# Early normed inputs in places of their own, the first projection by weight pieces, and new instruction orders

## The diff under test

- The first five normed inputs get places of their own (xn, and the buffers of Kt, Kh, Qt and gu of round 0); the third input is loaded into E1 and no longer waits for a buffer of the first two. Their transposes take the four banks 4 to 7.
- The first projection (F of round 0) goes piece by piece of the weights over four banks; every other projection waits for the weights piece by piece too.
- All five engines get new orders, in the ramp and in the turns. The zeros for masks are set ahead of the first norm, the resets behind the third; SyncE loads the parameters first and three inputs ahead of the weights.
- ScalarE runs one extra Square (tables) in the ramp.
- POOL issues the y stores of all tiles but the last two right behind its last product on those rows; SyncE issued them before.

Buffer plumbing (waits of round 0, the new semaphores) is cut from the diff.

```diff
...
-        ssx = sbn(2, "ssx", [128, 1])
+        ssx = sbn(4, "ssx", [128, 1])
...
-        xn1 = f2(kk[:])
+        xn_first = [xn[:]] + [f2(t[:]) for t in (Kt[0], Kh[0], Qt[0], gu[0])]
+        def xn_of(x):
+            return xn_first[x] if x < 5 else xn[:]
+        def xin_slot(x):
+            if x == 2:
+                return f2(E1[:]), d_xe, 16
+            k = x if x < 2 else (x - 3) % 2
+            return xin[k][:], d_xin[k], 16 if x < 2 else 16 * ((x - 3) // 2 + 2)
...
-                bk = proj_bank(("xT", i))
+                if xo(i) < 5:
+                    bk = SC + xo(i) % 4
+                    bank_of[("xT", i)] = bk
+                    take(bk)
+                else:
+                    bk = proj_bank(("xT", i))
                 w.wait_ge(d_par, 16)
                 w.wait_ge(g_xn, 3 * (xo(i) + 1))
                 pb = banks[bk][:].bitcast(BF16)
                 for c in range(8):
-                    mm = e.transpose(pb[:, hs(c)], (xn1 if xo(i) == 1 else xn)[:, hs(c)], idb[:])
+                    mm = e.transpose(pb[:, hs(c)], xn_of(xo(i))[:, hs(c)], idb[:])
                 mm.then_inc(t_xT, 1)
                 freed[bk] = (v_hT, xo(i) + 1)
-            def weights_in(g):
-                w.wait_ge(a_cast, 3 * (W_ORDER.index(g) + 1))
-                w.wait_ge(v_cast, 5 * (W_ORDER.index(g) + 1))
+            def piece_in(g, c):
+                w.wait_ge(*cast_of(8 * W_ORDER.index(g) + c))
+            def F_first():
+                bks = [proj_bank(("F0", b)) for b in range(4)]
+                w.wait_ge(v_hT, 2)
+                for c in range(8):
+                    piece_in(G_F, c)
+                    for b in range(4):
+                        col = 512 * G_F + 128 * b
+                        mm = e.matmul(banks[bks[b]][:, 0:256], w_in_sb[:, c, col:col + 128], hT[0][:, c, :],
+                                      start=(c == 0), stop=(c == 7))
+                        if c == 7 and b % 2 == 1:
+                            mm.then_inc(t_F, 1)
+                for b in range(4):
+                    freed[bks[b]] = (a_F, b // 2 + 1)
             def feat(g, r, bp, full, read):
                 bk = proj_bank((g, r, bp))
                 w.wait_ge(v_hT, xo(TILES[r][1]) + 1)
-                weights_in(g)
                 for bl in range(2):
                     col = 512 * g + 128 * (2 * bp + bl)
                     for c in range(8):
+                        piece_in(g, c)
...
-            xT(0), xT(1), F(0, 0), F(0, 1), xT(SI), FS(), Q(0, 0), QS(), Q(0, 1), xT(2), xT(3), F(1, 0), ZA(0, 0), F(1, 1), Q(1, 0), ZA(0, 1), ZAS()
-            ZB(0, 0), Q(1, 1), ZB(0, 1), ZBS(), U(0, 0), U(0, 1), V(0), scores_sample(), US(), V(1), scores(0), V(SI), I(0), I(1), V(2), I(SI)
-            o_u(0), I(2), scores(1), V(3), I(3), prepare(), state(1, 0), o_u(1), mix(0), ZA(1, 0), onT(0), state(1, 1), ZB(1, 0), mix(1), ZB(1, 1)
-            ZA(1, 1), out(0, 0), out(0, 1), xT(4), state(1, 2), U(1, 0), onT(1), U(1, 1), state(1, 3), out(1, 0), out(1, 1), xT(5)
+            xT(0), xT(1), F_first(), xT(SI), FS(), QS(), Q(0, 0), Q(0, 1), xT(2), ZA(0, 0), xT(3), F(1, 0), Q(1, 0), F(1, 1), ZA(0, 1), ZAS(), ZBS()
+            ZB(0, 0), scores_sample(), Q(1, 1), ZB(0, 1), V(0), V(1), U(0, 0), US(), U(0, 1), I(0), scores(0), I(1), V(SI), V(2), I(SI), scores(1)
+            o_u(0), I(2), I(3), V(3), prepare(), state(1, 0), onT(0), mix(0), ZA(1, 0), ZB(1, 0), o_u(1), mix(1), state(1, 1), ZB(1, 1), ZA(1, 1)
+            out(0, 0), onT(1), out(0, 1), state(1, 2), xT(4), U(1, 0), U(1, 1), state(1, 3), out(1, 0), xT(5), out(1, 1)
             for r in range(2, NR - 1):
                 (a, b), (c, d), (n0, n1), s = TILES[r - 1], TILES[r], following(r), SI if r == SQ else None
-                mix(s), o_turn(r), scores(a), F(r, 0), F(r, 1), scores(b), o_u(a), state(r, 0), ZA(r, 0), onT(s), Q(r, 0), out(s, 0), out(s, 1)
-                mix(a), Q(r, 1), onT(a), state(r, 1), o_u(b), ZB(r, 0), ZA(r, 1), mix(b), out(a, 0), out(a, 1), ZB(r, 1), state(r, 2), onT(b)
-                U(r, 0), U(r, 1), xT(n0), V(c), state(r, 3), V(d), I(c), out(b, 0), out(b, 1), xT(n1), I(d)
-            scores(12), F(7, 0), scores(13), o_u(12), F(7, 1), mix(12), Q(7, 0), Q(7, 1), I(14), onT(12), o_u(13), mix(13), out(12, 0), V(14)
-            out(12, 1), V(15), U(7, 0), onT(13), I(15), out(13, 0), out(13, 1), scores(14), U(7, 1), o_u(14), scores(15), ZB(7, 0), ZA(7, 0)
+                o_turn(r), mix(s), F(r, 0), scores(a), F(r, 1), scores(b), o_u(a), state(r, 0), ZA(r, 0), onT(s), Q(r, 0), mix(a), out(s, 0)
+                out(s, 1), Q(r, 1), onT(a), o_u(b), state(r, 1), mix(b), ZA(r, 1), ZB(r, 0), out(a, 0), out(a, 1), ZB(r, 1), onT(b), state(r, 2)
+                U(r, 0), xT(n0), U(r, 1), V(c), state(r, 3), out(b, 0), V(d), I(c), out(b, 1), xT(n1), I(d)
+            scores(12), F(7, 0), o_u(12), scores(13), F(7, 1), Q(7, 0), Q(7, 1), mix(12), I(14), onT(12), o_u(13), mix(13), out(12, 0), V(14)
+            out(12, 1), onT(13), V(15), U(7, 0), I(15), out(13, 0), out(13, 1), scores(14), U(7, 1), o_u(14), scores(15), ZB(7, 0), ZA(7, 0)
...
-                w.wait_ge(d_xin[x % 2], 16 * (x // 2 + 1))
-                if x in (1, 2):
+                buf, landed, count = xin_slot(x)
+                w.wait_ge(landed, count)
+                if 1 <= x < 5:
                     w.wait_ge(a_xsq, x)
-                    w.wait_ge(g_xn, x - 1)
-                elif x >= 3:
+                elif x >= 5:
                     w.wait_ge(t_xT, x)
-                e.activation(f2(szb[:]) if x < 3 else xn[:], xin[x % 2][:], AF.Square, accum_out=ssx[x % 2][:]).then_inc(a_xsq, 1)
+                if x >= 4:
+                    w.wait_ge(g_xn, 3 * (x - 4) + 1)
+                e.activation(f2(szb[:]) if x < 5 else xn[:], buf, AF.Square, accum_out=ssx[x % 4][:]).then_inc(a_xsq, 1)
...
+                if r == 0:
+                    e.activation(Tt[:, 2 * bp, :], psum(("F0", 2 * bp))[:, 0:256], AF.Tanh, scale=0.5)
+                    e.activation(Tt[:, 2 * bp + 1, :], psum(("F0", 2 * bp + 1))[:, 0:256], AF.Tanh, scale=0.5).then_inc(a_F, 1)
+                    return
...
+            def tables():
+                w.wait_ge(g_one, 1)
+                e.activation(rso[0][:], mhalf[:], AF.Square)
             def bounds():
                 w.wait_ge(v_lb, 1)
                 e.activation(lncol[:, :, 1], lncol[:, :, 0], AF.Tanh, scale=0.5).then_inc(a_lb, 1)
-            xsq(0), xsq(1), bounds(), cast(0, 0), cast(0, 1), xsq(SI), F(0, 0), F(0, 1), cast(1, 0), cast(1, 1), FS(), xsq(2), ln(0), cast(2, 0)
-            lnS(), cast(2, 1), QS(), Q(0, 0), Q(0, 1), xsq(3), exps(0), expsS(), cast(3, 0), cast(3, 1), F(1, 0), ZA(0, 0), cast(4, 0), F(1, 1)
-            cast(4, 1), ZA(0, 1), Q(1, 0), ZAS(), cast(5, 0), ln(1), cast(5, 1), ZB(0, 0), Q(1, 1), ZBS(), ZB(0, 1), exps(1), cast(6, 0), U(0, 0)
-            gvv(0), cast(6, 1), cast(7, 0), US(), U(0, 1), gvv(1), cast(7, 1), vh(0), gvv(SI), cast(8, 0), vh(1), vh(SI), cast(8, 1), xsq(4), gvv(2)
-            osq(0), s0c(1, 0), gvv(3), s0c(1, 1), vh(2), spatial_bias(), oq(1, 0), osq(1), ZA(1, 0), s0c(1, 2), vh(3), oq(1, 1), ZB(1, 0), ZA(1, 1)
-            s0c(1, 3), ZB(1, 1), fsq(0), oq(1, 2), U(1, 0), xsq(5), U(1, 1), oq(1, 3), fsc(0)
+            bounds(), xsq(0), xsq(1), cast(0, 0), xsq(SI), cast(0, 1), tables(), xsq(2), F(0, 0), F(0, 1), cast(1, 0), FS(), cast(1, 1), ln(0)
+            xsq(3), cast(2, 0), lnS(), Q(0, 0), cast(2, 1), Q(0, 1), QS(), exps(0), expsS(), cast(3, 0), ZA(0, 0), F(1, 0), cast(3, 1), F(1, 1)
+            cast(4, 0), Q(1, 0), cast(4, 1), ln(1), ZA(0, 1), ZB(0, 0), ZAS(), cast(5, 0), Q(1, 1), ZBS(), cast(5, 1), ZB(0, 1), exps(1), gvv(0)
+            cast(6, 0), gvv(1), cast(6, 1), US(), U(0, 0), vh(0), U(0, 1), xsq(4), cast(7, 0), cast(7, 1), cast(8, 0), gvv(SI), vh(1), gvv(2)
+            cast(8, 1), osq(0), vh(SI), s0c(1, 0), gvv(3), spatial_bias(), s0c(1, 1), oq(1, 0), ZA(1, 0), osq(1), ZB(1, 0), vh(2), oq(1, 1)
+            ZA(1, 1), s0c(1, 2), s0c(1, 3), ZB(1, 1), vh(3), oq(1, 2), fsq(0), xsq(5), U(1, 0), U(1, 1), oq(1, 3), fsc(0)
             for r in range(2, NR - 1):
                 z, (a, b), (c, d) = TILES[r - 2][1], TILES[r - 1], TILES[r]
                 (n0, n1), s = following(r), SI if r == SQ else None
-                fsq(z), osq(s), F(r, 0), fsc(z), F(r, 1), s0c(r, 0), osq(a), oq(r, 0), s0c(r, 1), ln(r), ZA(r, 0), Q(r, 0), xsq(n0), fsq(s), Q(r, 1)
-                osq(b), oq(r, 1), s0c(r, 2), ZB(r, 0), ZA(r, 1), fsc(s), s0c(r, 3), exps(r), ZB(r, 1), oq(r, 2), U(r, 0), fsq(a), U(r, 1), fsc(a)
+                fsq(z), osq(s), fsc(z), F(r, 0), F(r, 1), s0c(r, 0), osq(a), s0c(r, 1), oq(r, 0), ln(r), ZA(r, 0), Q(r, 0), xsq(n0), Q(r, 1), fsq(s)
+                osq(b), oq(r, 1), ZA(r, 1), fsc(s), s0c(r, 2), ZB(r, 0), exps(r), oq(r, 2), ZB(r, 1), U(r, 0), fsq(a), s0c(r, 3), U(r, 1), fsc(a)
                 gvv(c), oq(r, 3), xsq(n1), gvv(d), vh(c), vh(d)
```

(89 more changed lines are left out.)

## The program it belongs to

```python
h = _rms_norm(x, norm_g)
q, f, i, z_a, u, v, z_b = split(h @ w_in)          # 1024 -> 7 x 512
forget = lbr + (1.0 - lbr) * sigmoid(f); k = 1.0 - forget
o_a, s_new = _hgrn2_chunked(silu(q), log(forget), k, i, s0)
o_a = _rms_norm(o_a, hgrn_norm_g) * silu(z_a)
v_n = _layer_norm(gelu(v), sgu_ln_g, sgu_ln_b)
o_b = gelu(u) * _chunk_spatial_mix(v_n, w_s, b_s) * silu(z_b)
y = _rms_norm(x + concat(o_a, o_b) @ w_out, final_norm_g)
```

## Where the time went without the edit

| | |
|---|---|
| time, median of 3 runs | 390.31 us (388.62 to 390.89) |
| the profiled execution: time, and span of its slowest core | 391.2 us, 389.6 us |
| busy, TensorE products | 331.9 us (85%) |
| busy, VectorE / ScalarE / POOL | 269.7 / 261.6 / 212.2 us |
| TensorE busy, 0 to 20 us | 2.40 us |
| TensorE busy, 20 to 60 us | 29.11 us |
| TensorE busy, 60 to 100 us | 35.05 us |
| granted TensorE clock, 40 to 50 us | 0.53 |
| DMA, 0 to 100 us | 25.94 MB, mean 259 GB/s |

### Profiler output for the unedited kernel

One profiled execution on the slowest core, in us unless ns is written; L12 is line 12 of the kernel. 1 busy time (PEld: TensorE's weight loads), 2 busy tenths in 40 slices (PEclk: granted clock), 3 DMA queues, 4 the chain that ended last, 5 costly groups with the idle time before them and its releaser, 6 DMA issues.

```text
span 389.6 us, 8982 instructions; the slowest of 8 cores (382.6 to 389.6 us)
## 1 busy us (share of the span) xinstructions
PE 331.9 (85%) x2808; PEld 235.4 (60%) x2808; DVE 269.7 (69%) x591; ACT 261.6 (67%) x519; POOL 212.2 (54%) x188
## 2 busy tenths in 40 slices
PE   0286398989899899999999999999899999979980
PEld 0165287634676687578657865677648765735840
DVE  0327597769654999679967996667378648775853
ACT  3339969856554697579766976587648983783832
POOL 2512480044272548644865485718982777566773
PEclk9999599989699999999999999999999999989997
DMA  7988999997342536351625153400640043300243
GB/s 198 294 267 217 315 269 259 298 246 218 111 135 83 172 101 215 84 190 56 217 84 190 54 191 108 164 2 3 216 162 3 18 146 108 110 2 1 87 163 129
DMA packets 36913, 57.31 MB, mean 147 GB/s; under 512 B 2818, under 2 KB 20098, under 8 KB 36868
## 3 DMA queue, kind: packets, MB, share of 16 engines
q1 hardware_dynamic: 36868, 56.76, 46.6%
HBM read 42.85 MB, written 13.89 MB: 146 GB/s over the span
## 4 chain that ended last, share of the span: by engine, by line
PE 46%; ACT 13%; DVE 12%; issue 11%; POOL 8%; DMA 7%; SPq 1%; POOLq 0%; DVEq 0%; ACTq 0%
PE bank L326 19%; PE bank L473 11%; PE bank L348 8%; DMA gu<-w_out 3%; DMA idf<-c_idf 3%; ACT Tt L570 2%; DVE Spb L910 2%; ACT L570 2%; DVE t1all L972 2%; PE bank L311 2%; POOL xres L1153 1%; ACT L597 1%; DMA xin<-xp 1%; SPq L1198 1%; ACT on L677 1%
## 5 line engine op out<-in xcount | busy, mean ns | idle before, releaser
L326 PE MATMUL bank<-hT,w_in_sb 128*128 128x256 bf16 x1280 | 152.7, 278 | 8.1 <-DVE w_in_sb L783 6.1
L326 PEld LDWEIGHTS bank<-hT,w_in_sb 128*128 128x128 bf16 x1280 | 125.5, 100 | 27.0 <-issue 9.6
L473 PE MATMUL bank<-w_out_sb,mixT 128*128 128x512 bf16 x272 | 63.0, 385 | 4.4 <-POOL mixT L1182 3.0
L348 PE MATMUL bank<-w_in_sb,hT 128*128 128x512 bf16 x256 | 59.7, 382 | 0.4 <-DVE hT L798 0.3
L473 PEld LDWEIGHTS bank<-w_out_sb,mixT 128*128 128x128 bf16 x272 | 26.5, 99 | 35.3 <-issue 6.4
L1153 POOL TENSOR_TENSOR xres<-xres,gf_bc 128x1024 f32<-128x1024 f32 (+1 forms) x17 | 38.1, 2242 | 13.0 <-ACT xres L725 13.0
L348 PEld LDWEIGHTS bank<-w_in_sb,hT 128*128 128x128 bf16 x256 | 24.3, 99 | 27.9 <-issue 3.5
L1182 POOL TENSOR_TENSOR mixT<-t1all,gu 128x512 bf16<-128x512 bf16 x16 | 20.5, 1281 | 29.9 <-DVE t1all L972 29.6
L996 DVE TENSOR_TENSOR xres<-bank,xres 128x512 f32<-128x512 f32 x34 | 23.1, 685 | 15.7 <-PE bank L473 15.3
L1137 POOL TENSOR_TENSOR rso<-rso,mhalf 128x4 f32<-128x4 f32 x17 | 17.6, 1036 | 28.9 <-DVE rso L947 28.9
L661 ACT ACTIVATE vhat<-gv,vrs 128x512 bf16<-128x512 f32 x16 | 12.4, 807 | 29.7 <-DVE vrs L863 29.7
(11 more groups left out here) (180 smaller groups left out, 716.3 us busy)
## 6 DMA issues: line engine op xcount, KB each, us to landing
xin<-xp SPq DMA_DIRECT2D x16, 512.0 KB, 5.7
xres<-xp SPq DMA_DIRECT2D x16, 512.0 KB, 4.8
yp<-xres SPq DMA_DIRECT2D x14, 512.0 KB, 3.3
xres<-w_in SPq DMA_DIRECT2D x20, 256.0 KB, 7.2
s0buf<-s SPq DMA_DIRECT2D x16, 256.0 KB, 2.9
ss_o<-s0buf SPq DMA_DIRECT2D x16, 256.0 KB, 2.6
mixT<-w_in SPq DMA_DIRECT2D x8, 256.0 KB, 6.6
s0buf<-w_in SPq DMA_DIRECT2D x5, 256.0 KB, 8.3
```

Of the source, the lines that this page charges most:

```text
L326: mm = e.matmul(banks[bk][:, bl * 256:(bl + 1) * 256], w_in_sb[:, c, col:col + 128], hT[r % 2][:, c, :], start=(c == 0), stop=(c == 7))
L348: mm = e.matmul(banks[bk][:], src[:, c, :], w_in_sb[:, c, 512 * g:512 * g + 512], start=(c == 0), stop=(c == 7))
L473: mm = e.matmul(banks[bk][:], mixT[yo(i) % 2][:, c, :], w_out_sb[:, c, 512 * hf:512 * hf + 512], start=(c == 0), stop=(c == 7))
```

## On the chip

New time over old: 1.0502, so slower.

The changed kernel took 409.87 us, median of 4 runs (408.83 to 412.19), against 390.6 us for the kernel before (4 runs, 388.62 to 424.43): a ratio of 1.0502, interval 1.0439 to 1.0565. The ratios leave out slow runs, which took over 1.5% longer than the fastest of their kernel or in which one die was over 1% longer at a lower granted clock, here 424.43 and 412.19 us. The changed kernel is 5% slower, where 385.3 us had been forecast.

A forecast was written before the change was run, and what follows sets the result against it. The prediction held that TensorE sets the end, busy 331.9 of 389.6 us, with the constants' gate limiting the start's gain. It summed 390.3 - 4 - 1.5 + 0.5 = 385.3 us, range 379 to 391.5.

The forecast's parts named there:

- I charge 0.5 us in all: Cost term for 15 y stores issued by POOL: no row prices an issue, POOL has slack, so 0.5 us.
- The way to the other side: POOL's issues delay norm powers and products TensorE awaits, the constants' gate eats the start's gain: 394 us; slower 0.16.
- About 4 us from the start: Gain expected at the end from the new ramp, as the constants' gate passes on only part: about 4 us.
- its new second place there: VectorE's copy of I comes second instead of fifth behind the late constants, freeing TensorE's bank: worth 3 to 4 us.
- 9 us won by 60 us: TensorE time really won in the ramp before 60 us, out of 13.6 us made available: 9 us.
- The 7.68 us wait: TensorE's wait early in the ramp, said to be for POOL's third normed input; counted in the 13.6 us made available.
- 1.5 us from the new orders: Gain from new orders between 250 and 350 us, where TensorE idles 6.6 us: 1.5 us.

## Afterwards

### Why the prediction was wrong

The main causes of the measured 409.87 us are two. In the program it is the y stores on POOL: with the stores put back to SyncE, in SyncE's old order, the changed kernel took 388.66 us, 0.9885 of the kernel before, while the unaltered change took 1.0135 of it in the runs whose cores all had mean clocks of 0.957 or more; 1.0135 / 0.9885 = 1.025, or some 10 us. The rest, 1.0502 / 1.0135 = 1.036 or 14 us, is a granted TensorE clock of 0.81, which began on all eight cores of the profiled run at 67 to 69 us and ended at 229 to 232 us: a profiled run of the same program at mean clocks of 0.957 to 0.970 was 15.0 us shorter, and had all of that lead at 235 us.

- *"I charge 0.5 us in all" for 15 stores on POOL.* This is the step that failed: the price of a store was not read but guessed, and slack was taken from a busy share. POOL is busy for only 54% of the span, yet the small norm operations that later rows wait for stand in POOL's order right behind the store, and the chain that ended last goes through both. A store takes 0.66 us of issue and 0.56 us of waiting for POOL's own product. With nothing changed but the stores the kernel took 412.19 us against 391.99 us, 20 us for 15 stores; a turn with two stores grew by 2.6 us, and POOL's share of the chain that ended last went from 8% to 17%. In the new orders the stores, with SyncE's place for them, still cost some 10 us.
- *The way to the other side* (issues of a microsecond or more delay the norm powers in every turn; 394 us) had the right mechanism for the stores: an issue with its wait takes 1.2 us. The program at an undisturbed clock is at 1.0135 x 390.6 = 396 us, 2 us above that figure. It was given too small a chance. That the start's gain would be lost at the same time did not come: the new start alone won 3.1 us.
- *About 4 us from the start.* Right within the noise. The new start alone took 388.54 us against 391.63 us, 3.1 us less (1.9 to 4.5). The constants land behind all the weights, and VectorE's copy of I, which frees TensorE's bank, stands behind them; its new second place there was to bring 3 to 4 us. With the stores back on SyncE TensorE got that bank at 96.96 us instead of 100.39 us, 3.4 us earlier; in the profiled run of the change the constants themselves came 3.7 us later, and only 0.8 us was left.
- *9 us won by 60 us* was too much. TensorE was busy for 33.8 us by then instead of 31.5 us, since the new order made a wait of 6.00 us for ScalarE. It did not matter: without that wait TensorE stood 5.4 us for the bank behind the constants, and the kernel took 396.5 us. (The 7.68 us wait was for the fifth normed input, not the third as the prediction put it; the change took it away all the same.)
- *1.5 us from the new orders.* Not contradicted: with the stores back on SyncE the ratio is 0.9885, against 0.9917 for the new start alone, with intervals that overlap.
- *The clock* was in no term of the sum. What set it off is not settled. A wait of TensorE with a restart is not enough: a wait of 3.93 us put into the kernel before gave 393.94 us and clocks of 0.956 and more in six runs. The new start alone is not enough in most runs either: one of its six had cores at mean clocks of 0.86 to 0.93. The unaltered change had cores at mean clocks of 0.93 or less in six of nine runs, four of them in the first measurement; the kernel before, beside the experiments, in none of 25. But beside that first measurement one of its four runs took 424.43 us, and of these four only the profiled one has its clocks on record. That the change makes the low clock likelier is suggested by these counts and not shown.

So the parts are: 4.5 us won by the rest of the change, some 10 us lost to the stores, and 14 us to the clock, which three of the five later runs of the same program did not have.

### What to carry to other kernels

A DMA issue put on a compute engine costs that engine the issue and the wait for its own result, here 1.2 us for each transfer, and the engine's idle share does not pay for it where something that the critical engine waits for stands behind it in the order. Here the kernel lost 20 us for 15 stores, 1.3 us each, in the old orders and some 10 us, 0.7 us each, in the new ones. Look for the small operations (here the norm powers of one column) that follow such an issue. And when all products of a trace become longer at once, look at the granted clock by stretches ahead of any theory on orders, and run the same program again beside the others before the difference is put down to the change.

### What the runs showed of the hardware

- TensorE's granted clock has a stretch of 0.81 in the profiled run of the change, between its two levels of 0.50 (1.2 GHz) and 1.00 (2.4 GHz). It came on all eight cores within 2 us of each other, with TensorE busy nearly without a gap and the clock at 1.00 for some 4 us ahead of it. Near 97 us it fell to 0.50 on seven cores for 3 to 7 us and came back to 0.81, not to 1.00; and it went after some 163 us with TensorE still busy. The Trainium skill's page "TensorE: Matmul & The Clock Gate", section "Seeing it yourself", tells of a peak-current limiter that takes a whole die to 13/16 of the clock and holds it while the load lasts. The level agrees (13/16 = 0.8125, measured 0.81). The rest does not: the load lasted beyond 232 us, and in another run of the changed kernel cores 0, 1, 4 and 5 had mean clocks of 0.89 to 0.90 and cores 2, 3, 6 and 7 had 0.96 to 0.98, so pairs of cores, not dies. The last four took 389.4 to 393.4 us in that run, the first four 404.6 to 407.7 us.
- A store of 512 KB issued by POOL took it 0.62 to 0.77 us, in a queue of its own (the software queue of the page), and a y store on SyncE 0.34 us in the median before (0.33 to 0.92 us). The Trainium skill's page "DMA: Bandwidth & Descriptors", section "SWDGE vs HWDGE vs iDMA", says that a DMA issued from GpSimd has its descriptors computed in software on that engine's cores, and one from SyncE by hardware. The name of the queue and the longer issue fit that; the computing itself no row shows.
